# Input weights in four transfers, a stepwise first half, and parameter transfers issued later, in a hybrid decoder layer

**Profiler page.** The page is one execution under the profiler, slowest core; times in us unless marked ns, Lnnn a source line. Parts: engine busy times, 40 slices in busy tenths (PEclk is TensorE's granted clock), DMA queues, the critical chain, the costliest instruction groups (busy, mean ns, idle before and its releaser), DMA issues.

```text
span 1350.6 us, 21402 instructions
## 1 busy us (share of the span) xinstructions
PE 1161.1 (86%) x8090; PEld 657.5 (49%) x8091; DVE 527.1 (39%) x924; ACT 271.4 (20%) x354; POOL 26.4 (2%) x51
## 2 busy tenths in 40 slices
PE   7999999999999886877879899877777777879886
PEld 6999978865477432333333333433333333333332
DVE  2544389982433332223332322233332222332423
ACT  4333365322422100010111111111000011111012
POOL 5000020000000000000000000000000000000000
PEclk9999999999999899898999999999899898999999
DMA  9554433563157499999999998999999999999993
GB/s 267 188 187 170 177 141 135 183 251 127 63 209 320 169 427 424 426 427 427 427 427 426 425 425 356 402 428 427 427 427 426 424 426 429 427 426 426 426 424 142
DMA packets 66984, 448.71 MB, mean 332 GB/s; under 512 B 4046, under 2 KB 4176, under 8 KB 35600
## 3 DMA queue, kind: packets, MB, share of 16 engines
q1 hardware_dynamic: 65952, 446.71, 80.9%
q0 software_dynamic: 720, 0.60, 0.3%
q10 hardware_dynamic: 288, 1.06, 0.2%
HBM read 446.25 MB, written 2.10 MB: 332 GB/s over the span
## 4 chain that ended last, share of the span: by engine, by line
PE 55%; DMA 35%; DVE 4%; issue 3%; ACT 2%; SPq 1%; DVEq 0%; ACTq 0%
DMA wbuf<-in_ffn_w_up 33%; PE bank L1574 16%; PE bank L1258 9%; PE bank L1606 6%; PE bank L1314 5%; PE bank L1594 4%; PE bank L1346 4%; PE bank L1366 3%; PE bank L1549 2%; DMA wbuf<-in_w_in 2%; DVE w_split L807 1%; PE bank L1561 1%; SPq L417 1%; ACT arena L716 1%; PE bank L1505 1%
## 5 line engine op out<-in xcount | busy, mean ns | idle before, releaser
L1574 PE MATMUL bank<-wbuf,arena 128*32 128x256 f32 (+1 forms) x3520 | 287.4, 449 | 116.3 <-DMA wbuf<-in_ffn_w_up 71.0
L1574 PEld LDWEIGHTS bank<-wbuf,arena 128*32 128x32 f32 (+1 forms) x3520 | 137.3, 125 | 274.2 <-issue 148.5
L1606 PE MATMUL bank<-arena 128*128 128x512 f32 x480 | 213.1, 597 | 26.6 <-ACT arena L732 26.6
L1207 DVE TENSOR_TENSOR y<-bank,y 128x512 f32<-128x512 f32 x240 | 165.8, 691 | 135.4 <-PE bank L1606 135.4
L1161 DVE TENSOR_TENSOR arena<-bank,arena 128x128 f32<-128x128 f32 (+1 forms) x30 | 9.4, 313 | 420.8 <-ACT arena L727 420.8
L1606 PEld LDWEIGHTS bank<-arena 128*128 128x128 f32 x480 | 88.7, 190 | 153.3 <-issue 153.3
L1594 PE MATMUL bank<-wbuf,arena 128*32 128x512 f32 (+1 forms) x960 | 126.7, 595 | 0.8 <-DMA wbuf<-in_ffn_w_down 0.7
L722 ACT ACTIVATE arena<-bank 128x256 f32<-128x256 f32 (+1 forms) x30 | 12.6, 419 | 571.3 <-PE bank L1574 571.3
L807 DVE TENSOR_TENSOR w_split<-wbuf,w_split 128x4096 fp32r<-128x4096 f32 x21 | 92.8, 4419 | 50.3 <-ACT w_split L574 50.3
L574 ACT ACTIVATE w_split<-wbuf 128x4096 fp32r<-128x4096 f32 x21 | 76.2, 3626 | 131.4 <-DMA wbuf<-in_w_in 131.4
L1258 PE MATMUL bank<-x_hi,w_split 128*128 128x256 f32 x704 | 92.3, 283 | 3.7 <-DVE w_split L807 2.3
(11 more groups left out here) (312 smaller groups left out, 833.4 us busy)
## 6 DMA issues: line engine op xcount, KB each, us to landing
wbuf<-in_ffn_w_gate SPq DMA_DIRECT2D x60, 2048.0 KB, 18.1
wbuf<-in_ffn_w_up SPq DMA_DIRECT2D x60, 2048.0 KB, 22.6
wbuf<-in_ffn_w_down SPq DMA_DIRECT2D x60, 2048.0 KB, 21.9
wbuf<-in_w_in SPq DMA_DIRECT2D x22, 2048.0 KB, 7.5
wbuf<-in_w_out SPq DMA_DIRECT2D x8, 2048.0 KB, 8.0
y<-in_x SPq DMA_DIRECT2D x4, 1024.0 KB, 8.7
result<-y SPq DMA_DIRECT2D x4, 512.0 KB, 2.8
arena<-in_final_norm_g ACTq DMA_DIRECT2D x1, 1024.0 KB, 6.7
```

Of the source, the lines that this page charges most:

```text
L1207: V.tensor_tensor(cols, bank[1 + s % 3][:, :], cols, ALU.add).then_inc(y_added, 1)
L1574: ins = mm(bank[4][S * j:S * (j + 1), 0:width], xTe[:, kk * S:(kk + 1) * S], wbuf[:, b, j // (J // 2), a:a + width], start=(kk == 0), stop ...
L1606: mm(bank[1 + s % 3][:, :], selwT[S][:, c // groups, t * P:(t + 1) * P], o_sb[:, c % groups * COLS:(c % groups + 1) * COLS], start=True, s ...
```

**Timings so far.**

| what | value |
|---|---|
| median of three runs | 1352.85 us |
| the profiled execution, its own time | 1352.6 us |
| its span in the profile | 1350.6 us |
| TensorE busy | 1161.1 us, 86% |
| VectorE busy | 527.1 us, 39% |
| ScalarE busy | 271.4 us, 20% |
| HBM read | 446.25 MB, 332 GB/s over the span |
| mean granted TensorE clock | 0.964 |
| chain that ended last | TensorE 55%, DMA 35%, VectorE 4% |
| transfers of input weights | 22, of 2048 KB each |

**Task.**

```python
(c_a, c_g, g_q, g_k, g_v, g_g, g_low, f_q, f_k, f_v, f_f) = jnp.split(rmsnorm(x, norm1_g) @ w_in, split_points, axis=-1)
y_conv = conv_mixer(c_a, c_g, ...)                  # causal convolution, 31 taps
y_gla = gla_mixer(g_q, g_k, g_v, g_g, g_low, ...)   # gated linear attention, chunks of 64
y_fox = fox_mixer(f_q, f_k, f_v, f_f, ...)          # forgetting attention, blocks of 128
x = x + jnp.concatenate([y_conv, y_gla, y_fox], axis=-1) @ w_out
x = x + hier_moe(rmsnorm(x, norm2_g), ...)          # 32 experts, top 2 in the top group
return rmsnorm(x, final_norm_g)
```

**Change tried.** The first half of the input weights is loaded in four transfers of two contraction steps each, with a semaphore for each of the first three. TensorE goes through this half by contraction step, over all four tiles in each step, and waits for a quarter when it comes to it. The second half of the first chunk (and of the chunk that opens the second turn of the loop) goes pass by pass over all four tiles, with the wait for each part at its pass. The transposes of x use the PSUM banks in another order, so that banks 4 to 7 are read first, and TensorE waits for only part of the copies before its first matmul. GpSimd holds the parameter transfers until the second load into buffer 0 has landed, and the router's until the fourth has.

```diff
+        w_first = [sem(f"w_first{n}") for n in range(3)]
...
             for j in range(HALVES):
                 src, off = chunks[j // 2]
+                if j == 0:
+
+                    for n in range(4):
+                        dst = wbuf[:, 0, 0, n * HALF // 4:(n + 1) * HALF // 4].rearrange("p (k c) -> p k c", k=2)
+                        sp.dma_start(dst, src[:, 2 * n:2 * n + 2, off:off + COLS]).then_inc(
+                            w_first[n] if n < 3 else w_full[0][0], 16)
+                    continue
...
             small = w_in[0].rearrange("(p k) c -> p k c", k=KD)
+
+            pool.wait_ge(w_full[0][0], 32)
             pool.dma_start(w_small[:, :, 0:FH], small[:, :, O_FF:O_FF + FH]).then_inc(params_in, 16)
...
+            pool.wait_ge(w_full[0][0], 64)
             pool.dma_start(wr[:, :, 0:NG], router_group_w[0].rearrange("(k p) g -> p k g", p=P)).then_inc(router_in, 16)
...
-                                      bank[n][:, :].rearrange("p (k c) -> p k c", k=4),
+                                      bank[(n + 4) % 8][:, :].rearrange("p (k c) -> p k c", k=4),
...
-                    ins = nc.tensor.transpose(bank[n][:, i * P:(i + 1) * P], xs[:, t, :, n % 4 * 4 + i], ident[:, :])
+                    ins = nc.tensor.transpose(bank[(n + 4) % 8][:, i * P:(i + 1) * P], xs[:, t, :, n % 4 * 4 + i],
+                                              ident[:, :])
                 ins.then_inc(xs_turned, 1)
-            pe.wait_ge(xT_made, 2 * KD // 4)
...
-            whole = [(wbuf, 0, hT)]
...
                             with pe.Else():
-                                pe.wait_ge(w_full[0][0], 16)
-                                for c in range(CC):
-                                    tile(i, m, half, c, whole)
+                                for k in range(8):
+                                    if k % 4 == 0:
+                                        pe.wait_ge(xT_made, 5 + k // 4)
+                                    if k % 2 == 0:
+                                        pe.wait_ge(w_first[k // 2] if k < 6 else w_full[0][0], 16)
+                                    for c in range(CC):
+                                        at_k = k * COLS + c * P
+                                        ins = mm(bank[4 + c][:, 0:T], wbuf[:, 0, 0, at_k:at_k + P], hT[:, k, :],
+                                                 start=(k == 0), stop=False, skip_group_check=True)
+                                ins.then_inc(w_free[0], 1)
...
+                        pe.wait_ge(w_hi_made, i * (T_HALVES // 2) + (2 * m + half))
                         if m == 0:
-                            pe.wait_ge(x_hi_made, 4)
-                            pe.wait_ge(x_lo_made, 4)
-                        pe.wait_ge(w_hi_made, i * (T_HALVES // 2) + (2 * m + half))
+
+                            for p, (w_part, w_half, x_part) in enumerate(split):
+                                if p == 0:
+                                    pe.wait_ge(x_hi_made, 4)
+                                elif p == 1:
+                                    pe.wait_ge(x_lo_made, 4)
+                                else:
+                                    pe.wait_ge(w_lo_made, i * (T_HALVES // 2) + 1)
+                                for c in range(CC):
+                                    for k in range(8):
+                                        at_k = k * COLS + c * P
+                                        ins = mm(bank[4 + c][:, 0:T], w_part[:, 1, w_half, at_k:at_k + P],
+                                                 x_part[:, 8 + k, :], start=False, stop=(p == 2 and k == 7),
+                                                 skip_group_check=True)
+                                    if p == 2:
+                                        ins.then_inc(proj_done if c < CC - 1 else w_free[1], 1)
+                            continue
                         for c in range(CC):
                             tile(i, m, half, c, split)
```

**Predicted.** TensorE was taken to bound the front, behind a DMA start. The second half would end near 39.3 us instead of 48.2 us, 8.9 us off the path, with 1344.0 us predicted, between 1341.0 and 1348.0.

**Outcome.** The kernel now needs 0.98% less time.

The changed kernel takes 1340.74 us (median of four runs, 1339.74 to 1341.24) against 1353.59 us before: a ratio of 0.9902, 95% interval 0.9885 to 0.9919. It is faster by 12.9 us. Of the four runs of the kernel before, three are those that gave 1352.85 us; with the fourth, of 1355.98 us, its median is 1353.59 us. The profiled span went from 1350.6 to 1338.9 us, 11.7 us less.

A forecast was written before the change was run, and what follows sets the result against it.

The forecast's parts named there:

- Which part of the path mattered before: Front: input-weight transfers to 30.30 us, then second half's copy (3.63 us) and residue (4.43 us); TensorE unbroken only from 38.45 us.
- Landing of the second half, its copy and its residue: Second half of input weights, without parameter packets: lands near 19 to 20 us, copy ready near 23.5, residue near 28.
- Passes over four tiles hide the residue: Second half: two passes not needing the residue take 64 matmuls of 0.12 us, 7.7 us, and hide it.
- Start and length of the first half: First half of input weights: starts near 11.8 us, lasts 15.5 or 14.1 us, ends at 26 to 27.3 us.
- the turned factors: Between the halves: 0.7 us, after which the second half starts near 27.5 us.
- the short first half: First half on TensorE: 14.1 us if the clock stays full without the gap.
- the long one: First half on TensorE: the other length given, 15.5 us.
- The deferred packets as a way to be slower: Later loads: slower if deferred small packets held up weight halves TensorE is about to need; slower by over 0.2%, chance 0.04.
- The two stalls of 6 us: Weight halves held up by deferred small packets: two such stalls would give about 1356 us.
- Time saved in the front reaches the end nearly whole: Front to end: expert stage streams weights and starts when the front is done, so front savings should reach the end.

**Why the prediction came out short.**

The prediction was 1344.0 us with a range of 1341.0 to 1348.0 us. The time is 1340.7 us: the right direction and the right main mechanism, and just outside the range. The gain is 12.9 us where 8.9 us was forecast. 0.7 us of the difference is the kernel before, whose median moved from 1352.85 to 1353.59 us with a further run; the other 3.3 us are the forecast's.

**The main cause.** GpSimd's small parameter and router transfers had shared the DMA engines with the first two halves of the input weights, and TensorE could not run unbroken before the second half was there, copied and its residue made. From 17.1 to 26 us the DMA engines were full and moved 137 GB/s; without the router's packets they moved 387 GB/s in the same stretch. With parameters and router both held the second half of the weights was there at 20.5 us instead of 30.3 us; with only the router's held, at 23.5 us. Holding the small transfers, with nothing else changed, took the kernel to 1345.5 us, 8.0 us less than before; everything else of the change without that hold took it to 1352.7 us, which can't be told from no change (ratio 0.9993, 0.9984 to 1.0003). The other parts are worth something only once the hold has made room: together they bring the kernel from 1345.5 to 1340.7 us. They are the four transfers and the order by contraction step for the first half, the order by pass for the second, and the PSUM banks of the transposes. Without the four transfers the kernel took 1347.7 us, without the order by pass 1344.0 us; no run left out the order by contraction step or the banks alone.

**Which part of the path mattered before.** The prediction put the start of the path at the weight transfers and the end of TensorE's waiting at 38.45 us. That held. It also follows that the slow first half of the kernel before (15.5 us, at a clock of 0.91) cost it nothing: it was through at 32.6 us, and TensorE then still waited 0.94 us for the copy of the second half and 2.29 us for its residue.

**Landing of the second half, its copy and its residue.** Forecast at 19 to 20, 23.5 and 28 us; measured at 20.5, 24.2 and 28.6 us. Each came 0.5 to 0.7 us after the latest time forecast for it.

**Passes over four tiles hide the residue.** Forecast, and shown: with all three passes tile by tile TensorE waits 2.02 us for the residue and the kernel takes 1344.0 us, 3.2 us more; with the new order it doesn't wait.

**Start and length of the first half: the step that failed.** The prediction started the first half near 11.8 us, gave it 14.1 to 15.5 us, and with 0.7 us for the turned factors (four small matmuls between the halves) started the second half near 27.5 us. Its own terms give 26.6 us with the short first half and 28.0 us with the long one, so it stood nearer to the long one, and its start and 11.6 us of passes add up to 39.1 us, not to the 39.3 us that it went on with. The second half started at 24.66 us, 2.8 us earlier, and that is nearly all of the difference between the forecast end of the second half, 39.3 us, and the measured 36.2 us. Two terms were too large.

The first is the start, by 1.4 us. The end of the transposes was taken from the profile of before, 11.6 us, as if it were fixed. After the change they end at 10.4 us, and the first half follows without a wait. In the other seven profiles, whatever was changed, they end at 10.3 to 10.5 us. The rows of the transposes (duration of one in ns, least, median and greatest), before and after:

```profile
L1238 PE MATMUL bank<-ident,y x32: 272/417/479, 6.0 to 11.3; 128*128 128x128 f32 x32
```

```profile
L1249 PE MATMUL bank<-ident,y x32: 276/277/377, 5.8 to 10.1; 128*128 128x128 f32 x32
```

The PSUM banks and GpSimd's issuing each have a run against them: with the old order of banks and the hold the median was 277 ns, and with the new order and no hold it was 277 ns.

The second is the length, by 1.2 us. From 11.8 to 27.5 us, less 0.7 us, the forecast left 15.0 us for the first half; it took 13.8 us on the chain. The prediction had named the reason, a clock that stays full without the gap, but had only half counted on it. That the idle time ahead of the first half costs the clock is shown by three kernels. With the first half in one transfer TensorE waited 4.8 us, the granted clock fell to 0.50 (1.2 GHz) and the 64 matmuls took 15.74 us. With the hold put into the kernel before and nothing else it waited 3.35 us, the clock fell too and they took 15.67 us. With the first half in one transfer and seven small matmuls run in the wait, the clock stayed at 1.00 (2.4 GHz) and they took 14.05 us. The Trainium skill, Advanced Engine Details and Errata, section Clock Domains, says that TensorE's array clock is gated to 1.2 GHz when it is idle; these three agree.

The turned factors took 0.44 us instead of 0.7 us, which is the rest.

**The deferred packets as a way to be slower.** They did slow the weights again, later: the router's transfers are issued from 102.4 us on, and ScalarE waits 11.8 us for a half until 117.5 us, where it waited 8.6 us in the kernel before. TensorE is busy 129.0 of 130 us from 60 to 190 us before and after, so none of it reached the end. The two stalls of 6 us did not come.

**Time saved in the front reaches the end nearly whole.** Shown: 12.0 us at the end of the second half, 11.7 us in the span. The expert stage, compared over 739 us at 12 us apart, moves 409 GB/s in both kernels, with TensorE busy 601.8 and 602.1 us. All eight kernels agree: the second half ends at 36.2 to 48.2 us in their profiles, and the median time less that end is 1304.3 to 1306.1 us. A single execution is less exact, as the spans less that end go from 1302.4 to 1305.2 us.

The shortfall, then, was one of size and not of the main mechanism. A duration of the kernel before was carried over in part, although the wait that had shaped it was the one that the change takes away, and so was an end time that the clock of one execution had put off.

**What to carry to other kernels.**

Look for small transfers that run beside the first large ones, and issue them later if their readers allow it. Here 0.6 MB of them, much of it in pieces of 16 to 64 bytes by the kernel's text, put off a weight half by 9.8 us, and holding them was worth 8.0 us. Starting the first matmuls at the earliest data pays only together with that: work begun earlier in front of an unchanged wait moves the idle time, and the idle time can take the clock down with it. Here a start 6.9 us earlier gained nothing that way. When a change removes a wait of TensorE, price the matmuls behind it at the full clock. And before an end time of the first microseconds is carried over from a profile, see whether its matmuls ran at the rate of the later ones.

**What the runs showed of the hardware.**

- Seven router transfers, 0.3 MB in all, took the rate of a weight stream on the same DMA engines from 387 to 137 GB/s over 8.9 us, with the engines' busy share at 1.05 and 1.07 (a share of 1 is full; these rows go a little above it). One packet of the weights took 0.09 us on average without them and 0.27 us beside them. The Trainium skill, DMA: Bandwidth & Descriptors, section Queues, rings and completion order, says that each DMA engine takes turns between its queues packet by packet, and its section Bandwidth, Measured, says that transfers under 64 KB are dominated by their descriptors. Here three of the seven are under 64 KB and four are of 64 KB. Packets of both queues moved in the stretch, 443 of the weights' and 300 of GpSimd's, which agrees with taking turns. But GpSimd's took only 23.6% of the engines' time, so turns alone don't account for a third of the rate, and no run here shows what does.
- With everything but the hold, a start made 6.9 us earlier was worth nothing, since 7.39 us of idle time followed it and the first pass then took 6.76 us, most of it at a granted clock of 0.50 (1.2 GHz), instead of 4.00 us. Idle times of 3.35 and 4.8 us were followed by a clock of 0.50 as well; after 1.3 us of idle time in two kernels it stayed at 1.00.
- TensorE's first matmuls ran at half the later rate in all eight profiles, and the full clock came at 4.69 to 6.68 us in seven and at 9.77 us in one, though the first matmul started at 1.6 us in each.
- The same 2 MB transfer landed at 13.63, 13.69 and 15.07 us in three profiles of kernels that issue nothing else large ahead of it but x. With four smaller transfers TensorE waited for none of them in the two profiles that have the whole hold (the whole change, and the same with the second half tile by tile), and 1.3 us for the third in the two with the parameters not held.
